# Expert selection in four groups with query tiles between the steps, first-group products in the projection, constants on SyncE

## The chip, the cores and the metric

One Trainium2 chip, all 8 cores, each running the same program on its own data with no exchange between cores. The time is device microseconds of the slowest core. 2560.12 us is the median of three runs before the change (2559.55 to 2565.43).

## What is computed

One layer of a backbone for 128 context tokens and 512 latent tokens, width 2048, in fp32. Cut to what matters here:

```
h = RMSNorm(x) * (1 + scale1) + shift1                # scale, shift from SiLU(c) @ w_ada
B, C, x_in, r, k, v, low-rank parts, gates = split(h @ w_in)
y_B: RWKV-7 time mixing, 32 heads of 64, both directions
     a  = sigmoid(a0 + ad @ a_up)                     # rate, for each direction
     kk = k * k_k, normalised per head
     kd = k * (1 + (a - 1) * k_a)
     scan over tokens with r, decay, kd, v, -kk, kk * a
x = x + gate1 * ((sigmoid(gA) * y_A + sigmoid(gB) * y_B) @ w_mix)
h2 = RMSNorm(x) * (1 + scale2) + shift2
PEER(h2), 8 heads, 16 of 16384 experts for each token and head:
     q = h2 @ w_q; s = q . sub_keys (two sets of 128 keys per head)
     top 16 of each set, their 256 sums, top 16 of them -> expert ids, softmax -> weights g
     act = gelu(h2 . u_tab[ids]); out = sum of g * act * v_tab[ids]
x = x + gate2 * out; final RMSNorm
```

## The kernel before, in words

Each core does the projections that the mixer needs for all tokens, the mixer scans, and then the rest for its own 80 tokens (64 latent, 16 context). Tensors lie with channels on the 128 partitions. The stages run one after another, each an instruction block that all engines leave together: `front`, `project`, `rwkv`, `conv_own`, `gates_own`, `mix_own`, `select_experts`. An engine executes its list in program order and waits on semaphores; DMAs are issued from queues of SyncE (SP), ScalarE and GpSimd (POOL).

**`project`** makes 48 output tiles (32 of k and v with all 640 columns, 16 of r with 192). A tile takes two weight units of 512 KB. SP loads each (`ws.load`), three raw slots deep: load n waits for VectorE's low half of unit n - 3 (`lo_done`). ScalarE makes the high half (L128), VectorE the low half (L133), TensorE does three products for each pair of pieces (L143). Beside this VectorE computes 64 late tiles of the modulation from rows of `w_ada` (L154, two operations of 2.3 us for each tile, 1 MB each, three slots, loaded by POOL in `load_late`, L579), one for each half that it makes. After the first two of these loads POOL issues the 17 constants of the mixer (`load_constants`, L773 to 790, issued at L776); they are needed at tile 8 (`mi.make`). SP also loads the own tokens, in eight parts from tile 2 on, and ScalarE squares them from tile 3 on. ScalarE copies the results of the first 32 tiles out, VectorE those of the last 16 (L706). From tile 33 (`PREP`) on the preparation of the first group of heads is mixed in, one of 10 steps for each tile: TensorE `step_pe`, ScalarE `prepare_act` one tile later, and VectorE `kk_dve` (L944) at tile 39.

**`rwkv`** works on 8 groups of two pairs of heads. At its start, for the first group, ScalarE does the rates (`rates_act`, L994), POOL the products a * kk (L1558) and rate * k (L1561) (`prepare_pool`), VectorE the tiles a, b, r (L1368 to L1370, `prepare_dve`) and then k, rkd and `e_h` (L1378 to L1381, `finish_prepare_dve`). TensorE's first transposes wait for `e_h` (`turn_pe`, L1100).

**`select_experts`** first makes 16 query tiles (two for each head): TensorE multiplies a 1 MB weight tile with h2 (`ws.product`, L1784) and the result with the keys (L2467); ScalarE copies (L2572, L2574). The weight tiles stand in a ring of 5 slots: SP loads tile n once tile n - 5 is used. VectorE ranks a head from two query tiles in five parts (`part_of`: key set 0, key set 1, pairs, places, settle, which ends in L2680). The heads are two groups of four; a group's ids and weights are turned by TensorE (`turn_picks`, L2476 and L2477), copied by VectorE (`take_ids`, L2696) and ScalarE (`take_weights`). When group 0 is turned (after query tile 11), POOL starts the gathers. There are 80 steps, 40 for each group; a step handles 2 tokens of 64 picks, 128 rows of `u_tab` and of `v_tab`, 1 MB each. In step t POOL gathers `u` and `v` into one of 4 slots: `u` waits until the step four before is scored, `v` until it is combined (L2451, L2455). TensorE spreads the tokens' h2 over the partitions in two halves (`spread_h`, L2516, L2517), VectorE multiplies and sums (L2733), ScalarE does the gelu (L2586), VectorE weighs (L2723), and TensorE adds the weighted rows of `v` (`combine`, L2526, 8 products). TensorE's order is spread t + 1, then combine t - 1. The last 4 heads are ranked in steps 0 to 19, one part for each step, and group 1 is turned in the spread of step 20.

What sets the order of work here is written out by hand: the loops over tiles and steps, and tables such as `TURN_AT`, `EXP_AT` and `part_at`.

## Time and profile before

| | |
|---|---|
| median of 3 runs | 2560.12 us |
| profiled execution | 2552.03 us |
| its slowest core (core 1), span from first to last instruction | 2549.8 us |
| its fastest core (core 5) | 2516.1 us |
| busy, core 1 | PE 91%, PEld 72%, VectorE 60%, ScalarE 32%, POOL 19% |
| bytes read from HBM, core 1 | 485.79 MB |
| `project` | from about 216 to 787 us |
| `rwkv` | from about 787 us |
| `select_experts` | from about 1963 us to the end |

Busy is the time in which an engine executes something, so a busy TensorE need not be at its peak. The granted clock is TensorE's clock as a share of full speed. The DMA share is the mean busy share of the core's 16 DMA engines. Times in the rows are microseconds from the start of the span.

### The profile page before, as it was taken

To read this page: it belongs to the slowest core of one execution; us is meant where nothing else is said; L and a number is where in the kernel's file an instruction comes from. 1 tells how busy PE (TensorE), PEld (TensorE's weight loads), DVE (VectorE), ACT (ScalarE), POOL (GpSimd) and SP (SyncE) were. 2 spreads that over 40 slices of the span, in tenths; PEclk is the share of its full clock that TensorE was granted. 3 is DMA by queue.
4 is the path that set the end of the run, shared out by engine and by line. 5 is a ranking of instruction groups with operands and counts; after the bars stand their busy time and mean duration, and the time that the engine had idled before them with its cause. 6 is when DMAs were issued, how large, how long until landed. Compare 5 with 4: busy or idle time off the path is not lost. (4 is left out here: it accounts for less than half of the span.)

```text
span 2549.8 us, 57925 instructions; the slowest of 8 cores (2516.1 to 2549.8 us)
## 1 busy us (share of the span) xinstructions
PE 2310.5 (91%) x25824; PEld 1844.1 (72%) x25824; DVE 1542.0 (60%) x2484; ACT 818.9 (32%) x1165; POOL 472.5 (19%) x473
## 2 busy tenths in 40 slices
PE   5678999999996999999999988999888999999998
PEld 2458999999995888888888887865556944444444
DVE  4874888888745546446456453467775686444444
ACT  3232122332342544435435431257654111000001
POOL 0011000111002422422422430000000132232321
PEclk8788999999998999999999997878999999999998
DMA  8867778788652011011011031898985799999996
GB/s 266 256 214 244 258 250 262 255 290 297 225 180 75 15 39 51 4 49 49 5 51 49 6 117 62 273 307 282 313 277 209 262 315 335 343 335 332 341 337 214
DMA packets 142551, 512.74 MB, mean 201 GB/s; under 512 B 19312, under 2 KB 35024, under 8 KB 105696
## 3 DMA queue, kind: packets, MB, share of 16 engines
q1 hardware_dynamic: 99856, 249.16, 29.5%
q0 software_dynamic: 33712, 239.69, 28.5%
q10 hardware_dynamic: 8736, 20.21, 2.1%
q8 instruction: 204, 3.34, 0.5%
q14 instruction: 43, 0.35, 0.1%
HBM read 485.79 MB, written 23.22 MB: 200 GB/s over the span
## 5 line engine op out<-in xcount | busy, mean ns | idle before, releaser
L2733 DVE CUSTOM_DVE_ANT_0 e_prod<-e_u,e_h_ps 128x1024 f32<-128x1024 f32 x160 | 195.3, 1221 | 249.9 <-DMA e_u<-in_u_tab,e_ids 220.4
L143 PE MATMUL kvr_ps<-h_hi,kvr_w_hi 128*128 128x320 f32 (+1 forms) x1280 | 310.0, 307 | 14.1 <-DVE kvr_w_lo L133 14.1
L143 PE MATMUL kvr_ps<-h_lo,kvr_w_hi 128*128 128x320 f32 (+1 forms) x1280 | 307.0, 305 | 0.0
L143 PE MATMUL kvr_ps<-h_hi,kvr_w_lo 128*128 128x320 f32 (+1 forms) x1280 | 306.4, 305 | 0.0
L154 DVE CUSTOM_DVE_ANT_0 kvr_prod<-kvr_ada,cond_rows 128x2048 f32<-128x2048 f32 x128 | 293.7, 2294 | 16.9 <-DMA kvr_ada<-in_w_ada_rows 14.7
L2526 PE MATMUL e_o_ps<-e_v,e_act 128*80 128x512 f32 x640 | 288.0, 593 | 1.0 <-DVE e_act L2723 1.0
L1802 DVE TENSOR_TENSOR own_w_lo<-own_w,own_w_hi 128x2048 fp32r<-128x2048 f32 x88 | 200.4, 2289 | 87.8 <-ACT own_w_hi L1794 87.6
L1520 POOL TENSOR_TENSOR r_m_l<-r_m,r_masks 128x768 f32<-128x768 f32 x80 | 156.1, 1954 | 434.9 <-PE r_bank L1166 199.6
L143 PEld LDWEIGHTS kvr_ps<-h_hi,kvr_w_hi 128*128 128x128 f32 x1280 | 223.6, 191 | 15.7 <-issue 11.2
L128 ACT ACTIVATE kvr_w_hi<-kvr_w_raw 128x1024 fp32r<-128x1024 f32 x96 | 100.2, 1058 | 393.0 <-PE kvr_ps L143 335.7
L143 PEld LDWEIGHTS kvr_ps<-h_lo,kvr_w_hi 128*128 128x128 f32 x1280 | 223.8, 191 | 0.3 <-issue 0.3
L143 PEld LDWEIGHTS kvr_ps<-h_hi,kvr_w_lo 128*128 128x128 f32 x1280 | 223.6, 191 | 0.0
L1433 DVE TENSOR_TENSOR r_xt<-r_xt,r_bank 128x768 f32<-128x768 f32 x80 | 81.3, 1016 | 230.8 <-PE r_bank L1180 230.8
L1794 ACT ACTIVATE own_w_hi<-own_w 128x2048 fp32r<-128x2048 f32 x88 | 168.4, 1915 | 145.0 <-PE g_ps L1818 47.8
L2526 PEld LDWEIGHTS e_o_ps<-e_v,e_act 128*80 128x80 f32 x640 | 95.9, 150 | 146.9 <-issue 137.0
L133 DVE TENSOR_TENSOR kvr_w_lo<-kvr_w_raw,kvr_w_hi 128x1024 fp32r<-128x1024 f32 x96 | 117.2, 1233 | 112.6 <-ACT kvr_w_hi L128 112.4
L2516 PE MATMUL e_h_ps<-e_h_hi,e_pick_one 128*128 128x512 f32 x320 | 143.8, 449 | 35.0 <-DVE e_score L2733 25.3
L2586 ACT ACTIVATE e_hidden<-e_score 128x1 f32<-128x1 f32 x80 | 23.6, 295 | 449.7 <-DVE e_score L2733 449.7
L2516 PEld LDWEIGHTS e_h_ps<-e_h_hi,e_pick_one 128*128 128x128 f32 x320 | 60.1, 188 | 129.6 <-issue 83.5
L1166 PE MATMUL r_bank<-r_x,r_m_l 64*64 64x64 f32 x4160 | 145.7, 226 | 8.5 <-DVE r_x L1436 6.8
L1166 PEld LDWEIGHTS r_bank<-r_x,r_m_l 64*64 64x64 f32 x4160 | 135.5, 141 | 19.5 <-DVE r_x L1436 12.9
L1180 PE MATMUL r_bank<-r_xt,r_t_sb 64*64 64x64 f32 x4160 | 135.0, 219 | 7.4 <-ACT r_t_sb L1333 6.0
(409 smaller groups left out, 4312.2 us busy)
## 6 DMA issues: line engine op xcount, KB each, us to landing
own_w<-in_w_own SPq DMA_DIRECT2D x114, 1024.0 KB, 9.8
kvr_ada<-in_w_ada_rows POOLq DMA_DIRECT2D x63, 1024.0 KB, 7.6
kvr_w_raw<-in_w_kvr SPq DMA_DIRECT2D x96, 512.0 KB, 6.6
fr_rows<-in_w_ada_rows SPq DMA_DIRECT2D x20, 1024.0 KB, 9.3
s_kv<-kvr_out ACTq DMA_DIRECT2D x32, 416.0 KB, 8.1
fr_ada<-in_w_ada_early SPq DMA_DIRECT2D x12, 1024.0 KB, 12.7
r_kv<-s_kv SPq DMA_DIRECT2D x28, 416.0 KB, 4.0
x_in<-in_x SPq DMA_DIRECT2D x16, 320.0 KB, 11.9
```

Source lines behind the costliest of these rows:

```text
L128: act.activation(self.hi[self.part_slot[n]], self.raw[self.raw_slot[n]], ACT.Copy).then_inc(self.hi_done, 1)
L133: dve.tensor_tensor(self.lo[s], self.raw[self.raw_slot[n]], self.hi[s].bitcast(F32), ALU.subtract).then_inc(self.lo_done, 1)
L143: last = pe.matmul(out[:, bank, 0:t1 - t0], w, x[:, part * UK + k, t0:t1], start=(part == 0 and k == 0 and i == 0), stop=(part == 1 and k ...
L154: dve.tensor_tensor_reduce(prod, tile, cond_rows[:, g, :], 1.0, 0.0, ALU.mult, ALU.add, mod[:, m, g:g + 1]).then_inc(done, 1)
L1166: last = pe.matmul(pair_of(level, 0, b)[half(f), at:at + TOK], m_l[half(f), u, :], x[half(f), u, :], start=True, stop=True)
L1180: last = pe.matmul(pair_of(level, 1, b)[half(f), at:at + TOK], t_sb[half(f), u, :], xt[half(f), u, :], start=True, stop=True)
L1520: pool.tensor_tensor(m_l[:, batch(b)], m[:, batch(b)], masks[:, level, None, :].to_broadcast((P, count(b), TOK)), ALU.mult).then_inc(ml_do ...
L1794: act.activation(self.hi[:, s % self.PARTS], self.raw[self.slot[self.splits[s]]].rearrange("p n c -> p (n c)"), ACT.Copy).then_inc(self.hi ...
L1802: dve.tensor_tensor(self.lo[:, s % self.PARTS], self.raw[self.slot[self.splits[s]]].rearrange("p n c -> p (n c)"), self.hi[:, s % self.PAR ...
L2516: pe.matmul(place, pick_one[:, t % 2, :], h_hi[:, col], start=True, stop=False)
L2526: last = pe.matmul(o_ps[0:NO, c, :], act_out[:, t % 2, first:first + NO], v[:, t % SLOTS, c * 512:(c + 1) * 512], start=(t == 0), stop=(t ...
L2733: dve.tensor_tensor_reduce(prod[:], u[:, t % SLOTS, half * HALF_D:(half + 1) * HALF_D], h_ps[:, half, :], 1.0, 0.0, ALU.mult, ALU.add, sco ...
```

## The change

1. `load_constants` is issued by SP, in `project` before the weights of tile 2's turn, instead of by POOL.
2. The first group's products a * kk, a * em and rate * k are done by VectorE in tiles 43, 44 and 45 of `project` (two operations each), and the rates by ScalarE in tile 44. The product a * kk goes to a scratch place in the memory of `sg`. At the start of `rwkv` VectorE makes the b and r tiles from it (`first_products_dve`) and then k, rkd and `e_h` as before; ScalarE and POOL have nothing to do there for the first group.
3. The heads are four groups of two. A step handles 4 tokens of 32 picks, still 128 rows; there are still 80 steps, 20 for each group. Eight query tiles come before the steps, and group 0 is turned after query tile 6. Query tiles 8 to 15 come in steps 3, 7, 11, 15, 23, 27, 31 and 35: TensorE does the product when the step's first half is scored, into the place of that half, then combine t - 1, then the scores, and the second half of the next spread waits for ScalarE's copy of them. The heads 2 and 3 are ranked in steps 2 to 11, 4 and 5 in 20 to 29, 6 and 7 in 40 to 49.

```diff
--- before.py
+++ after.py
@@ -562,6 +562,8 @@
 
             sync.dma_start(bias[:], io["b_ada"]).then_inc(bias_loaded, 16)
             for r in range(N):
+                if r == 2:
+                    mi.load_constants(sync, io)
                 for slot in range(2):
                     load_weights(2 * r + 5 + slot)
                 if r - LOAD_1 in range(PARTS):
@@ -587,7 +589,6 @@
 
             for m in range(1, SLOTS):
                 load_late(m)
-            mi.load_constants(pool, io)
             for m in range(SLOTS, N_LATE):
                 load_late(m)
                 if (m - SLOTS) % 2 == 0 and (m - SLOTS) // 2 + 1 - MODULATE in range(PARTS):
@@ -648,6 +649,8 @@
                         act.wait_ge(h_stored[q], 16 * PARTS // 2)
                 if r - PREP - 1 in range(N_PREP):
                     mp.prepare_act(act, r - PREP - 1, 0)
+                if r == PREP + 11:
+                    mp.rates_act(act, 0)
                 act.wait_ge(copied, r + 1)
                 act.dma_start(result, out[:, s, 0:result.shape[-1]]).then_inc(stored[s], 16)
                 if r - SQUARE in range(PARTS):
@@ -707,6 +710,12 @@
                     last.then_inc(copied, 1)
                 if r == PREP + 6:
                     mp.kk_dve(dve, 0)
+                if r == PREP + 10:
+                    mp.first_b_dve(dve)
+                if r == PREP + 11:
+                    mp.first_a_dve(dve)
+                if r == PREP + 12:
+                    mp.first_kd_dve(dve)
 
 
 TOK = 64
@@ -770,10 +779,10 @@
         self.const_loaded, self.low_done, self.made = (nc.alloc_semaphore("mi_" + n) for n in ("const", "low", "made"))
         self.group_loaded, self.r_loaded = nc.alloc_semaphore("mi_group"), nc.alloc_semaphore("mi_r")
 
-    def load_constants(self, pool, io):
+    def load_constants(self, sync, io):
 
         half = lambda f: slice(f * TOK, (f + 1) * TOK)
-        const = lambda dst, src: pool.dma_start(dst, src).then_inc(self.const_loaded, 16)
+        const = lambda dst, src: sync.dma_start(dst, src).then_inc(self.const_loaded, 16)
         const(self.kv[:, 0], io["dirs"])
         const(self.low[:].rearrange("p k d t -> p (k d) t"), io["lora"].rearrange("n p t -> p n t"))
         for dst, src in ((self.ident, "ident"), (self.head_ones, "r_head_ones"), (self.par, "r_par"), (self.ends, "ends"),
@@ -943,6 +952,30 @@
                 dve.wait_ge(self.b_out, NS * i)
             dve.scalar_tensor_tensor(self.a_t[:, p], self.kv[:, p, 0, :], self.param(PAIRS * i + p, 0), self.root(p), ALU.mult,
                                      ALU.mult).then_inc(self.prep_dve, 1)
+
+    def first_tmp(self, p):
+
+
+        return self.sg[:].rearrange("p s n -> p (s n)")[:, p * NV:(p + 1) * NV]
+
+    def first_b_dve(self, dve):
+        self.wait_pe(dve, 0, "cum11")
+        for p in range(PAIRS):
+            self.wait_act(dve, 0, f"aa{p}")
+            self.wait_dve(dve, 0, f"kk{p}")
+            dve.tensor_tensor(self.first_tmp(p), self.aa[:, p], self.a_t[:, p], ALU.mult).then_inc(self.prep_pool, 1)
+
+    def first_a_dve(self, dve):
+        chunks = self.a_t[:].rearrange("p a (c t) -> p a c t", t=TOK)
+        for p in range(PAIRS):
+            self.wait_pool(dve, 0, f"aa_kk{p}")
+            self.wait_act(dve, 0, f"em{p}1")
+            dve.tensor_tensor(chunks[:, p], chunks[:, p], self.em[:, p, :, 1, :], ALU.mult).then_inc(self.prep_dve, 1)
+
+    def first_kd_dve(self, dve):
+        for p in range(PAIRS):
+            self.wait_act(dve, 0, f"rate{p}")
+            dve.tensor_tensor(self.aa[:, p], self.aa[:, p], self.kv[:, p, 0, :], ALU.mult).then_inc(self.prep_pool, 1)
 
     def prepare_act(self, act, k, i):
         if k == 0:
@@ -1369,6 +1402,13 @@
                 step(dve.scalar_tensor_tensor(chunks(b_t[:, p]), chunks(b_t[:, p]), -1.0, em[:, p, :, 0, :], ALU.mult, ALU.mult))
                 step(dve.tensor_tensor(r_t[:, i % 2, p], r_in[:, p], e_l[:, p], ALU.mult))
 
+        def first_products_dve(dve):
+            chunks = lambda t: t.rearrange("p (c t) -> p c t", t=TOK)
+            for p in range(PAIRS):
+                dve.scalar_tensor_tensor(chunks(b_t[:, p]), chunks(mp.first_tmp(p)), -1.0, em[:, p, :, 0, :], ALU.mult, ALU.mult
+                                         ).then_inc(prep_dve, 1)
+                dve.tensor_tensor(r_t[:, 0, p], r_in[:, p], e_l[:, p], ALU.mult).then_inc(prep_dve, 1)
+
         def finish_prepare_dve(dve, i):
 
             step = lambda instruction: instruction.then_inc(prep_dve, 1)
@@ -1595,7 +1635,6 @@
         @block.scalar
         def _(act):
             act.wait_ge(ready, READY)
-            mp.rates_act(act, 0)
             for s in range(NS):
                 turn_act(act, 0, s)
             for n in range(4):
@@ -1617,8 +1656,7 @@
             dve.memset(bonus[half(0), SLOT_A], 0.0).then_inc(ready, 1)
             dve.memset(c_q[:], 1.0).then_inc(ready, 1)
             dve.wait_ge(ready, READY)
-            for k in (7, 9):
-                prepare_dve(dve, k, 0)
+            first_products_dve(dve)
             finish_prepare_dve(dve, 0)
             for s in range(NS):
                 products_dve(dve, 0, s)
@@ -1647,8 +1685,6 @@
         @block.gpsimd
         def _(pool):
             pool.wait_ge(ready, READY)
-            for k in range(2):
-                prepare_pool(pool, k, 0)
             for i in range(N_GROUPS):
                 inverse_pool(pool, i, lambda k: prepare_pool(pool, k, i + 1) if i + 1 < N_GROUPS else None)
 
@@ -2353,7 +2389,10 @@
                                   ALU.add).then_inc(step, 1)
 
 
-GROUPS_OF_HEADS, TURN_AT, EXP_AT = 2, 11, {2: 0, 4: 1, 7: 2, 10: 3}
+GROUPS_OF_HEADS, TURN_AT, EXP_AT = 4, 6, {2: 0, 4: 1}
+FIRST_QUERIES = 8
+QUERY_AT = {3: 8, 7: 9, 11: 10, 15: 11, 23: 12, 27: 13, 31: 14, 35: 15}
+RANK_FROM = {0: 2, 20: 4, 40: 6}
 
 
 def select_experts(nc, io, ws, h2, picks, x1, gate2, y_stored):
@@ -2420,9 +2459,12 @@
 
 
         PARTS = 5
-        part_at = lambda t: (HG + t // PARTS, t % PARTS) if t < (H - HG) * PARTS else None
-        ids_at = lambda t: (t + 1) // (HG * PARTS) if t < (H - HG) * PARTS and (t + 1) % (HG * PARTS) == 0 else None
-        assert all(ids_at(g * HG * PARTS - 1) == g and g * HG * PARTS - 1 < g * NR - SLOTS for g in range(1, G))
+        part_of_step = {t0 + n: (head + n // PARTS, n % PARTS) for t0, head in RANK_FROM.items() for n in range(HG * PARTS)}
+        ids_of_step = {t0 + HG * PARTS - 1: head // HG for t0, head in RANK_FROM.items()}
+        part_at, ids_at = part_of_step.get, ids_of_step.get
+        assert all(t < g * NR - SLOTS for t, g in ids_of_step.items())
+        assert all(t < min(n for n, (head, part) in part_of_step.items() if 2 * head + part == r and part < 2)
+                   for t, r in QUERY_AT.items())
 
         @block.sync
         def _(sync):
@@ -2477,7 +2519,7 @@
                     last = pe.matmul(weights_ps(g)[rows, :], flat, of_token, start=True, stop=True)
                 last.then_inc(turned, 1)
 
-            for r in range(2 * H):
+            for r in range(FIRST_QUERIES):
                 if r >= 2:
                     pe.wait_ge(q_copied, r - 1)
                 ws.product(pe, r, q_ps(r), h2, WIDE)
@@ -2492,8 +2534,8 @@
                     last.then_inc(h_turned, 1)
                 if r == TURN_AT:
                     turn_picks(0)
-            scores_of(2 * H - 1)
-            pe.wait_ge(s_copied, 2 * H)
+            scores_of(FIRST_QUERIES - 1)
+            pe.wait_ge(s_copied, FIRST_QUERIES)
             pe.wait_ge(ids_ready, 1)
             pe.wait_ge(weights_ready, 1)
 
@@ -2501,6 +2543,8 @@
 
                 pe.wait_ge(one_ready, t + 1)
                 for half in range(2):
+                    if half and t - 1 in QUERY_AT:
+                        pe.wait_ge(s_copied, QUERY_AT[t - 1] + 1)
                     if t == 0:
                         pe.wait_ge(lo_done, 2)
                     else:
@@ -2529,9 +2573,15 @@
 
             spread_h(0)
             for t in range(STEPS):
+                if t in QUERY_AT:
+                    pe.wait_ge(scored, 2 * t + 1)
+                    ws.product(pe, QUERY_AT[t], q_ps(0), h2, WIDE)
+                    combine(t - 1)
+                    pe.wait_ge(scored, 2 * t + 2)
+                    scores_of(QUERY_AT[t])
                 if t + 1 < STEPS:
                     spread_h(t + 1)
-                if t >= 1:
+                if t >= 1 and t not in QUERY_AT:
                     combine(t - 1)
             combine(STEPS - 1)
 
@@ -2565,13 +2615,16 @@
                     last = act.activation(weights[rows, g * NR:(g + 1) * NR, j], weights_ps(g)[rows, :], ACT.Copy)
                 last.then_inc(weights_ready, 1)
 
-            for r in range(2 * H):
+            def take_query(r, place):
                 ws.wait_used(act, r + 1)
                 if r >= 2:
                     act.wait_ge(scored_keys, r - 1)
-                act.activation(q[:, r % 2, :], q_ps(r)[:, 0:NO], ACT.Copy).then_inc(q_copied, 1)
+                act.activation(q[:, r % 2, :], place[:, 0:NO], ACT.Copy).then_inc(q_copied, 1)
                 act.wait_ge(scored_keys, r + 1)
                 act.activation(scores[:, r], s_ps, ACT.Copy).then_inc(s_copied, 1)
+
+            for r in range(FIRST_QUERIES):
+                take_query(r, q_ps(r))
                 if r == 5:
                     act.wait_ge(h_turned, 1)
                     for half in range(2):
@@ -2585,6 +2638,8 @@
                 act.wait_ge(scored, 2 * t + 2)
                 act.activation(hidden[:, t:t + 1], score[:, t, 0:1], ACT.Gelu_apprx_tanh, bias=score[:, t, 1:2]
                                ).then_inc(gelu_done, 1)
+                if t in QUERY_AT:
+                    take_query(QUERY_AT[t], q_ps(0))
                 if part_at(t) and part_at(t)[1] == 3:
                     exp_of(part_at(t)[0])
                 if ids_at(t):
```

## Rows read from the trace of the kernel before

**Rows 1.** Spans of the cores, slowest core
```profile
core 1: 2549.8 us, clock 0.942
```

**Rows 2.** Timeline of VectorE, start of project: start us, us, what [idle before]
```profile
236.83 1.23 DVE L133 TENSOR_TENSOR kvr_w_lo<-kvr_w_raw,kvr_w_hi 128x1024 fp32r<-128x1024 f32 x1 [1.27 <-ACT kvr_w_hi L128]
251.65 2.29 DVE L154 CUSTOM_DVE_ANT_0 kvr_prod<-kvr_ada,cond_rows 128x2048 f32<-128x2048 f32 x1 [13.59 <-DMA kvr_ada<-in_w_ada_rows]
...
268.13 1.23 DVE L133 TENSOR_TENSOR kvr_w_lo<-kvr_w_raw,kvr_w_hi 128x1024 fp32r<-128x1024 f32 x1 [0.49 <-ACT kvr_w_hi L128]
...
275.17 1.23 DVE L133 TENSOR_TENSOR kvr_w_lo<-kvr_w_raw,kvr_w_hi 128x1024 fp32r<-128x1024 f32 x1 [1.27 <-ACT kvr_w_hi L128]
```

**Rows 3.** DMA issues, 216 to 236 us; KB each, median us to landing
```profile
kvr_ada<-in_w_ada_rows POOLq DMA_DIRECT2D x5, 1024.0 KB, 21.4
r_low<-s_lora POOLq DMA_DIRECT2D x1, 1664.0 KB, 21.2
```

**Rows 4.** Window: engines' busy us, granted clock, DMA share, GB/s
```profile
240.00:246.00 6.00, 6.00 (x43) 6.00 (x42) 0.00 (x0) 1.06 (x1) 0.00 (x0) 1.00 1.00 251
```

**Rows 5.** Timeline of TensorE, start of rwkv
```profile
803.59 0.66 PE L1100 MATMUL r_bank<-r_ident,r_b_t 128*128 128x128 f32 x2 [19.63 <-DVE r_e_h L1381]
```

**Rows 6.** Timeline of VectorE, start of rwkv
```profile
788.19 0.08 DVE L1618 MEMSET r_c_q<- 128x24 f32 x1
790.42 2.64 DVE L1368 TENSOR_TENSOR r_a_t<-r_a_t,r_em 128x832 f32<-128x832 f32 x1 [2.16 <-POOL r_b_t L1558]
...
798.81 1.01 DVE L1369 SCALAR_TENSOR_TENSOR r_b_t<-r_b_t,r_em 128x832 f32<-128x832 f32 x1
...
800.21 1.01 DVE L1378 TENSOR_TENSOR r_k_t<-r_aa,r_em 128x832 f32<-128x832 f32 x1
...
801.68 1.01 DVE L1378 TENSOR_TENSOR r_k_t<-r_aa,r_em 128x832 f32<-128x832 f32 x1
...
803.14 0.30 DVE L1381 RECIPROCAL r_e_h<-r_em 128x26 f32<-128x26 f32 x1
```

**Rows 7.** Windows of the expert steps; the last columns clock, DMA share, GB/s
```profile
2046.00:2081.00 35.00, 35.00 (x107) 17.68 (x107) 29.94 (x113) 4.58 (x10) 11.31 (x12) 1.00 0.88 287
2140.00:2160.00 20.00, 16.98 (x51) 7.76 (x50) 13.19 (x42) 4.07 (x8) 3.82 (x5) 0.91 0.99 326
2200.00:2300.00 100.00, 92.17 (x257) 40.47 (x255) 42.55 (x95) 4.71 (x16) 30.06 (x32) 1.00 0.99 337
```

**Rows 8.** Timeline of TensorE in the steps: two combines, and the turn
```profile
2057.32 3.59 PE L2526 MATMUL e_o_ps<-e_v,e_act 128*80 128x512 f32 x8
...
2062.60 3.59 PE L2526 MATMUL e_o_ps<-e_v,e_act 128*80 128x512 f32 x8
...
2152.39 0.32 PE L2476 MATMUL e_h_ps<-e_ident,t_ids_f 80*64 80x40 f32 x4 [1.75 <-DVE t_ids_f L2680]
...
2153.65 0.77 PE L2516 MATMUL e_h_ps<-e_h_hi,e_pick_one 128*128 128x512 f32 x1 [0.83 <-ACT e_weights L2565]
```

**Rows 9.** Timeline of SP, one small issue in rwkv
```profile
804.32 0.43 SPq L1662 DMA_DIRECT2D r_up<-in_w_low  x1
```

**Rows 10.** Timeline of VectorE, tiles 39 and 45 of project
```profile
737.12 2.07 DVE L944 SCALAR_TENSOR_TENSOR r_a_t<-r_kv,r_par,r_em 128x832 f32<-128x832 f32 x2
...
773.28 0.69 DVE L706 COPY kvr_out<-kvr_ps 128x192 f32<-128x192 f32 x3 [0.76 <-PE kvr_ps L143]
```

**Rows 11.** Timeline of VectorE, ends of the second and fourth head's ranking
```profile
1996.50 0.17 DVE L2680 SCALAR_TENSOR_TENSOR t_ids_f<-picks 80x16 f32<-80x16 f32 x1
...
2017.12 0.17 DVE L2680 SCALAR_TENSOR_TENSOR t_ids_f<-picks 80x16 f32<-80x16 f32 x1
```

**Rows 12.** Timeline of TensorE, one query product
```profile
2010.32 3.74 PE L1784 MATMUL e_h_ps<-h,own_w 128*128 128x128 f32 x32
```

**Rows 13.** SP's issues of query weights; duration ns, first and last start us
```profile
L1761 SPq DMA_DIRECT2D own_w<-in_w_own x11: 327/328/328, 1969.7 to 2010.3; - x11
```

**Rows 14.** Gathers of u from 2100 to 2500 us, issue to landing
```profile
DMA to landing us min/median/max: 13.3/16.0/17.4
```

## The prediction

> **What bounds the kernel now.** I read four things, in this order. First the spans of the cores: the slowest, core 1, takes 2549.8 us [rows 1]. The profiled execution took 2552.03 us, 2.2 us more than that span, and the median of the runs, 2560.12 us, is 8.1 us above it. I sum against 2552.03 and add the 8.1 at the end. Then the waits of the engines in the three places that the diff touches, and last the windows of the expert steps.
>
> *Start of the projection.* VectorE makes a low half of the weights every 7.04 us when nothing is late (268.13 to 275.17). Half 5 starts at 236.83 and half 9 at 275.17: 38.34 us for what is due after 4 x 7.04 = 28.16, and VectorE stood 13.59 us in between for a row tile of `w_ada` [rows 2]. So **10.2 us** are lost, and TensorE, which needs each half, loses them too. The late row was issued behind the 17 constants on POOL's queue; rows issued in that stretch landed 21.4 us after issue, the 1664 KB `lora` block 21.2 [rows 3]. From 240 to 246 us the DMA engines were full and moved only 251 GB/s, as the short packets of the constants went through [rows 4].
>
> *Start of the mixer.* TensorE stands 19.63 us until `e_h` is there [rows 5], while ScalarE, POOL and VectorE make rates, products and tiles of the first group one after another [rows 6].
>
> *Expert steps.* In 2200 to 2300 us, as in every window behind the first hundred, the DMA share is 0.99 and the rate 337 GB/s [rows 7]. A step gathers two tensors of 128 rows of 8 KB, 2.097 MB: 6.2 us. TensorE could do a step in 2062.60 - 2057.32 = 5.28 us [rows 8]. The steps are bound by bytes: what counts is when the gathers start and which other bytes share the engines with them.
>
> **The change, part by part.**
>
> *Constants on SP.* The 17 issues leave POOL's queue, so that row tiles 3 to 5 no longer stand behind them. Their 3.08 MB (the sizes of all 17; dirs and lora are 2.5 of it) go out after weight 8, which SP may load once half 5 is made, at 238.1. SP needs 17 x 0.43 = 7.3 us to issue them [rows 9], until 245.4, and weight 9 could be loaded from 245.1 on, so SP's own time costs 0.3 us. But the data of weight 9 stand behind 3.08 MB in SP's queue. With half of 337 GB/s, 3.08 + 0.52 MB take 21.4 us, so it is there at some 260 plus 2 for the landing, and ScalarE wants it at 263.9 (half 9 is due at 264.99). Of these 2 us of slack short packets take 6 x (337 - 251) / 337 = 1.5 [rows 4, 7]. I keep 1 us of stall: gain **9.2**; its ends are 10.2, and 0 if weight 9 is as late as the row tile was. The first own-token tile stands behind too, but ScalarE squares it beside TensorE's work.
>
> *First group in the projection.* Six VectorE products move to tiles 43 to 45, two to a tile, 2.0 us the pair. The pair at 737.12 is of that size, 2.07 us, and tile 39 kept its distance with it; in tiles 44 to 47 VectorE waits 0.76 us for TensorE before its copy and longer for ScalarE after it [rows 10]. ScalarE's two rates fall into its wait for that copy. Cost 0 behind TensorE's products; if that cover is too thin at the short tiles, 3 x 0.5 = 1.5 us. What is left at the mixer's start is b, r, b, r, k, rkd, k, rkd, `e_h`. By the starts in [rows 6] b and r take 800.21 - 798.81 = 1.40, k and rkd 1.47 and 1.46, `e_h` 0.30: together 6.03. Begun at 788.3, behind the last memset, that ends at 794.3 instead of 803.14 + 0.30 = 803.44. Gain **9.1**, for no POOL step is left in this chain. Lower end: if the first b and r cost what a product cost beside POOL (2.64 for the first a, [rows 6]), 4 us less, 5.1. TensorE still waits for `e_h` last.
>
> *Four groups.* Gathers start when the head that closes group 0 is ranked: the second instead of the fourth, 2017.12 - 1996.50 = 20.6 us sooner [rows 11]; TensorE has just ended a query product then (3.74 us each, [rows 12]). Against this stand bytes. SP issues weight tiles 5 to 15 from 1969.7 to 2010.3, each when the tile five before it is used [rows 13]. All had landed before the gathers began. Now tiles 12 to 15 and half of tile 11 are still to come, 4.7 MB: 13.9 us at 337 GB/s. The old start was late on TensorE: the first four pairs had nearly landed when the steps began, and in 2046 to 2081 the share was 0.88, 0.12 x 35 = 4.2 us of empty DMA [rows 7]. Now steps begin as the first `u` lands, and that is gone. New holes come instead. Each of 8 query tiles puts 3.7 + 0.4 us of TensorE between two steps, some 10 us instead of 6.2; two more turns hold up a spread by 1.75 + 0.83 us of waits and 0.5 of turning, 3.1 us, as one does now [rows 8]. Over four steps with a query tile TensorE needs 4 x 5.28 + 4.1 = 25.2 us, the gathers 24.9, and a weight tile 3.1 more. TensorE is never behind for long, but with four slots a delay of 4 us leaves little queued; I take 0.5 us of empty DMA for each, 4 us (ends 0 and 12). The nearest row is the old turn: 3.1 us late, and 2140 to 2160 still has 0.99 and 326 GB/s [rows 7]. Stage: -20.6 + 13.9 - 4.2 + 4 = **-6.9**, ends -10.9 and +1.1. Waits added: SP's loads of tiles 13 to 15 wait for steps, and behind them only constants of the end; ScalarE's copy of a query stands ahead of the next gelu, which has over 4 us of room; POOL waits for each group's ids, made eight steps or more ahead.
>
> The sum: -9.2 - 9.1 - 6.9 = -25.2; 2552.0 - 25.2 = 2526.8, and with 8.1 for the median 2534.9.
>
> **Rivals.** *R1, query tiles empty the queues*, 11 us instead of 4: the stage gives nothing, 2552.0 - 18.3 + 8.1 = 2541.8. For it: a query tile in every fourth step from 3 to 15, with VectorE ranking in most of them. Against: the full share beside the old turn.
>
> *R2, the constants only change whom they delay.* Weight 9 comes some 9 us late and the 9.2 is not gained: 2544.1. For it: landings of 21 us with these packets in the way [rows 3], against 2 us of slack. Against: the 1 MB row tiles leave that queue. No row shows weights behind short packets in SP's queue. The Trainium skill (DMA: Bandwidth & Descriptors, section Queues, rings and completion order) states that a DMA engine takes the descriptors of one ring in order and goes round between rings; by that rule the weights would pay for the constants ahead of them and the row tiles would not, which is this rival. Whether the trace agrees, only the changed kernel can show.
>
> *R3, the steps are bound by latency*, and this one ends slower. If a gather of `u` takes its 16.0 us from issue to landing [rows 14] whatever else is queued, each delay in the loop of four slots reaches the end: 8 x 4.1 + 2 x 3.1 + 13.9 - 20.6 = +32.3 for the stage, +14.0 with the other parts, 2574.1. It decides from a stage loss of 18.3 us on. Against it: 337 GB/s at a share of 0.99 for 400 us.
>
> *R4, half of the first two gains and none of the stage*, another wait ending last in each: 2552.0 - 9.2 + 8.1 = 2550.9; with a little more lost it is no change.
>
> **Chances.** 0.3%, 7.7 us, is about what a measurement of this kernel can tell from no change. Forecast 0.66, R1 0.13, R2 0.10, R4 0.06, R3 and what else ends slower 0.05. Faster are the forecast, R1 and R2, 0.89; same 0.06; slower 0.05. The range takes in R1 and R2 and, below, the better ends of the terms with 3 us for the spread of runs: 2526 to 2548.
>
> **What would show it.** Right: no wait of VectorE for `w_ada` near 240 and halves 7.04 us apart; TensorE's wait for `e_h` about 10.5 us; tiles 43 to 47 at their old distance; the first gather 20 us sooner after the first query product, and the first score 8 to 10 us behind it; a DMA share of 0.97 or more until the last gathers. Wrong: ScalarE waiting for weight 9 (R2); a share under 0.93 in steps 3 to 36 (R1); landings of `u` that stay at 16 us after a query tile with a falling rate (R3).

## The result, and the profile after

The changed kernel takes 2525.65 us (median of 11 runs, 2511.99 to 2540.24), the kernel before beside it 2550.52 us (11 runs, 2541.21 to 2565.43). The ratio is 0.9893, 95% interval [0.9864, 0.9922]: 1.07% of 2550.52, 27 us (20 to 35) less; the two medians are 24.9 us apart. Two later measurements of the same two kernels, on chips that are called 14 and 15 below, gave 0.9928 [0.9907, 0.9950] and 0.9935 [0.9914, 0.9956], 18 us (13 to 24) and 17 us (11 to 22). The forecast was 2534.9 in a range of 2526 to 2548; the median lies 0.35 us below that range.

The profiled execution took 2514.52 us. Its cores, by span and granted clock:

```profile
core 1: 2493.5 us, clock 0.957
core 2: 2512.7 us, clock 0.956
...
core 7: 2512.7 us, clock 0.952
```

The slowest core is now core 2, where it was core 1 with 2549.8 us [rows 1]. These two spans are 37.1 us apart, more than the change gives. The stage of the own tokens, which no line of the diff touches, shows why. First the window of that stage and of the expert stage on core 1 before (us, then busy time of PE, PEld, DVE, ACT, POOL with instructions, granted clock, DMA share, GB/s), then the same two of core 2 after:

```profile
1579.90:1963.10 383.20, 351.45 (x1529) 248.56 (x1529) 248.53 (x212) 199.71 (x140) 0.81 (x2) 0.88 0.86 280
1963.10:2532.00 568.90, 526.89 (x1855) 274.68 (x1856) 294.05 (x900) 48.84 (x138) 150.57 (x162) 0.99 0.93 318
```

```profile
1571.50:1938.50 367.00, 331.05 (x1528) 231.13 (x1528) 248.28 (x212) 199.79 (x140) 0.74 (x2) 0.95 0.89 292
1938.50:2495.50 557.00, 515.87 (x1903) 278.18 (x1904) 294.07 (x902) 57.37 (x154) 150.92 (x162) 0.98 0.95 325
```

Same 1528 or 1529 matmuls, but 383.2 us at a granted clock of 0.88 and 367.0 us at 0.95 (both means lie between TensorE's two levels, 1.2 and 2.4 GHz). As a mean of the cores this stage took 374.8 us in that one profile and 364 to 369 us in all the others, with or without the change; the profiled execution of before happened to have a low clock there (0.90 as a mean of the cores, and 0.95 in the others). So I compare stages and not spans. This table has the mean over the eight cores of each profiled execution, worked out from the first and last starts of one line per stage (projection: first to last product of the projection; gap: from there to the first transposed tile of the mixer; mixer: from there to the first product of the own tokens; own: from there to the first query product; expert: first query product to last combine):

```
kernel           projection    gap   mixer     own  expert
before               580.8    19.9   775.8   374.8   568.9
changed              575.5    10.8   780.7   364.4   557.6
c1_constants         579.1    19.9   776.6   366.1   568.4
c2_products          581.8    10.8   775.7   364.8   569.0
c3_groups            580.5    19.9   776.2   366.1   560.6
c4_spread            570.4    10.8   777.8   365.1   559.9
d0_after             575.6    10.8   778.3   365.4   558.9
d1_queries_first     577.8    10.9   777.5   367.1   569.5
d2_even              576.6    10.8   778.3   364.8   554.1
d3_lora_later        573.1    10.8   775.0   366.1   559.3
e1_spread_even       574.1    10.8   778.2   368.7   559.9
e2_spread_only       571.0    19.9   781.0   367.4   571.5
f1_both              570.8    10.8   777.2   368.0   559.3
f0_after             576.3    10.8   779.2   367.3   561.7
```

The three parts of the change stand in three columns: 5.3 us in the projection, 9.1 in the gap, 11.3 in the expert stage. In the two later profiles of the changed kernel, d0 and f0, they are 5.2, 9.1 and 10.0 and 4.5, 9.1 and 7.2 us against the same profile of before, 24.3 and 20.8 together.

**Projection.** The wait of VectorE for `w_ada` [rows 2] is gone, but a new one has come. VectorE's low halves 6 to 9 on core 2 (timeline: start, duration, engine, line, tile):

```profile
244.34 1.23 DVE L133 TENSOR_TENSOR kvr_w_lo<-kvr_w_raw,kvr_w_hi 128x1024 fp32r<-128x1024 f32 x1 [1.27 <-ACT kvr_w_hi L128]
...
251.38 1.23 DVE L133 TENSOR_TENSOR kvr_w_lo<-kvr_w_raw,kvr_w_hi 128x1024 fp32r<-128x1024 f32 x1 [1.27 <-ACT kvr_w_hi L128]
...
258.42 1.23 DVE L133 TENSOR_TENSOR kvr_w_lo<-kvr_w_raw,kvr_w_hi 128x1024 fp32r<-128x1024 f32 x1 [1.27 <-ACT kvr_w_hi L128]
...
270.75 1.23 DVE L133 TENSOR_TENSOR kvr_w_lo<-kvr_w_raw,kvr_w_hi 128x1024 fp32r<-128x1024 f32 x1 [6.57 <-ACT kvr_w_hi L128]
```

The first three stand 7.04 us apart, as forecast; half 9 then starts at 270.75, 12.33 us on, after 6.57 us of waiting for ScalarE's high half. What it waits for is in the timelines of SP's issues and of ScalarE on the same core:

```profile
238.92 0.95 SPq L785 DMA_DIRECT2D r_kv<-in_dirs  x1
239.92 0.81 SPq L785 DMA_DIRECT2D r_low<-s_lora  x1
...
244.52 5.86 SPq L785 DMA_DIRECT2D r_sel_p<-in_sel  x1
250.43 4.42 SPq L785 DMA_DIRECT2D r_sel_own<-in_sel  x1
254.89 3.03 SPq L785 DMA_DIRECT2D r_sel_c<-in_sel  x2
...
262.17 2.83 SPq L122 DMA_DIRECT2D kvr_w_raw<-in_w_kvr  x2
...
269.66 1.06 ACT L128 ACTIVATE kvr_w_hi<-kvr_w_raw 128x1024 fp32r<-128x1024 f32 x1 [11.27 <-DMA kvr_w_raw<-in_w_kvr]
```

SP began the constants at 238.92 and could issue weight 9 only at 262.17. The 17 issues took 23.2 us where I had put 7.3; the four issues of small `sel` tables alone held it for 13.3 us. On POOL's queue, before the change, the same 17 issues behind the same two blocks took 9.6 us, and none of them more than 0.81. Weight 9 itself was quick: 7.5 us from its issue to ScalarE's use. Core 2 wins most of its 5.29 us of lateness back, as its next three halves come 5.69, 5.68 and 6.16 us apart. Read the same way on all cores (what the distances of the halves are above 7.04 us, less the shorter ones that follow, against a kernel in which none is late), two cores, core 2 among them, lose about 1 us in this place and six 5.3 to 7.8, instead of 10.2 on core 1 before (7.2 to 10.2 on the eight).

**Gap.** TensorE's wait for `e_h`, which was 19.63 us [rows 5]; VectorE's first and last step ahead of it; and one pair of the products that moved, with the copies of their tiles:

```profile
784.18 0.66 PE L1133 MATMUL r_bank<-r_ident,r_b_t 128*128 128x128 f32 x2 [10.52 <-DVE r_e_h L1421]
```

```profile
777.98 1.02 DVE L1408 SCALAR_TENSOR_TENSOR r_b_t<-r_sg,r_em 128x832 f32<-128x832 f32 x1
...
783.72 0.31 DVE L1421 RECIPROCAL r_e_h<-r_em 128x26 f32<-128x26 f32 x1
```

```profile
757.62 0.69 DVE L709 COPY kvr_out<-kvr_ps 128x192 f32<-128x192 f32 x3 [0.54 <-PE kvr_ps L143]
758.22 1.95 DVE L973 TENSOR_TENSOR r_a_t<-r_a_t,r_em 128x832 f32<-128x832 f32 x2
760.09 2.35 DVE L133 TENSOR_TENSOR kvr_w_lo<-kvr_w_raw,kvr_w_hi 128x1024 fp32r<-128x1024 f32 x2
762.98 0.69 DVE L709 COPY kvr_out<-kvr_ps 128x192 f32<-128x192 f32 x3 [0.54 <-PE kvr_ps L143]
```

The pair takes 1.95 us, and the copies keep their 5.36 us (757.62 to 762.98) with 0.54 us of waiting for TensorE left before each: the work is hidden, with little room left in the tile.

**Expert stage.** The first gather and the first score of core 2, whose first query product starts at 1938.5; then three windows around the last two query tiles (they start at 2194.9 and 2221.0) and one behind them:

```profile
1973.15 1.05 POOL L2493 DMA_INDIRECT e_u<-in_u_tab,e_ids  x1 [34.09 <-DVE e_ids L2751]
...
1981.17 1.22 DVE L2788 CUSTOM_DVE_ANT_0 e_prod<-e_u,e_h_ps 128x1024 f32<-128x1024 f32 x1 [5.59 <-DMA e_u<-in_u_tab,e_ids]
```

```profile
2180.00:2200.00 20.00, 17.81 (x85) 10.57 (x84) 7.32 (x23) 1.91 (x8) 5.62 (x6) 0.91 0.95 317
2200.00:2220.00 20.00, 19.27 (x61) 9.93 (x60) 10.64 (x24) 1.45 (x5) 5.61 (x6) 1.00 0.92 303
2220.00:2240.00 20.00, 19.28 (x81) 11.45 (x80) 7.37 (x15) 1.10 (x4) 5.61 (x6) 1.00 0.93 319
2300.00:2400.00 100.00, 92.39 (x274) 42.67 (x275) 46.45 (x114) 8.56 (x24) 30.77 (x33) 0.98 0.99 338
```

The gathers start 34.6 us behind the first query product, against 55.4 on core 1 before (2018.5 - 1963.1), 20.8 us sooner (22.2 as a mean of the eight cores); the first score follows 8.0 us later. The share stays at 0.97 or more around the first six query tiles, and is low only here, around the last two: (0.05 + 0.08 + 0.07) x 20 = 4.0 us of empty DMA. TensorE is busy 19.3 of 20 us in two of the windows. My reading is that it works off what it was behind, and that with four slots the gathers wait for it; d2 below puts it to the test.

At the start of the steps more was won than I had counted. The first 62.5 us behind the first gather, on core 1 before and on core 2 after:

```profile
2018.50:2081.00 62.50, 58.85 (x265) 38.87 (x264) 39.34 (x141) 8.69 (x23) 19.88 (x21) 0.96 0.88 294
```

```profile
1973.20:2035.70 62.50, 50.78 (x212) 30.84 (x211) 38.92 (x140) 8.50 (x22) 19.76 (x21) 0.95 0.99 336
```

The DMA engines stood empty for some 0.12 x 62.5 = 7.5 us of it before and for less than 1 us after; as a mean of the eight cores, 9.6 and 0.6 us.

### The profile page after: what moved, and what is told of

Its sections match the earlier page's. It is cut to its first block and busy times, and to the rows that moved or that the text cites. A ratio compares the mean times of both kernels' runs of the same rounds, so it can differ in the third digit from the quotient of the medians.

```text
span 2512.7 us, 58056 instructions; the slowest of 8 cores (2493.3 to 2512.7 us)
## 1 busy us (share of the span) xinstructions
PE 2289.7 (91%) x25872; PEld 1836.4 (73%) x25872; DVE 1539.7 (61%) x2490; ACT 827.2 (33%) x1181; POOL 453.6 (18%) x452
## 5 line engine op out<-in xcount | busy, mean ns | idle before, releaser
L143 PE MATMUL kvr_ps<-h_hi,kvr_w_hi 128*128 128x320 f32 (+1 forms) x1280 | 308.9, 306 | 10.5 <-DVE kvr_w_lo L133 10.5
L1560 POOL TENSOR_TENSOR r_m_l<-r_m,r_masks 128x768 f32<-128x768 f32 x80 | 156.2, 1956 | 528.9 <-ACT r_m L1347 264.4
L1213 PEld LDWEIGHTS r_bank<-r_xt,r_t_sb 64*64 64x64 f32 x4160 | 127.2, 135 | 17.2 <-ACT r_t_sb L1366 11.1
```

The costliest lines, as they stand in the source:

```text
L143: last = pe.matmul(out[:, bank, 0:t1 - t0], w, x[:, part * UK + k, t0:t1], start=(part == 0 and k == 0 and i == 0), stop=(part == 1 and k ...
L1213: last = pe.matmul(pair_of(level, 1, b)[half(f), at:at + TOK], t_sb[half(f), u, :], xt[half(f), u, :], start=True, stop=True)
L1560: pool.tensor_tensor(m_l[:, batch(b)], m[:, batch(b)], masks[:, level, None, :].to_broadcast((P, count(b), TOK)), ALU.mult).then_inc(ml_do ...
```

## The experiments

Each was compared with the kernel before on its own chip. Ratios carry some 0.003 of uncertainty, so most readings are from the traces.

**c1_constants**: the kernel before, with the constants on SP alone.

```
             for r in range(N):
+                if r == 2:
+                    mi.load_constants(sync, io)
...
-            mi.load_constants(pool, io)
```

> The kernel before with one part of the change: the 17 mixer constants issued by SP ahead of weight 9. Theory (from the trace after: SP was held 23 us by these issues and weight 9 came late): VectorE's wait for w_ada near 240 us goes, and ScalarE's wait for weight 9 takes part of its place; from the start of the low half at 237 to the one at 288 us a core loses 0 to 7 us instead of the 10.2 of before. The time falls by 3 to 8 us, ratio 0.997 to 0.999. Term A as predicted: 9.2 us, ratio 0.9964. Rival R2: nothing is gained, ratio within 0.001 of 1.

Measured: 0.9955 [0.9923, 0.9988]; the interval holds both theories, and its middle, 11 us, is more than the trace of this run can account for. The trace tells more: SP is held again (on core 2 `r_sel_p` 6.48 us, `r_sel_c` 5.63), weight 9 is issued at 263.06, and half 9 comes 14.74 us behind half 8. The projection takes 579.1 us instead of 580.8 as a mean of eight cores. Cores 0 and 1 had a low clock there and pull that mean up; the other six take 576.7 us, where they took 580.4 before, 3.7 less. Two windows of core 1:

```profile
225.00:240.00 15.00, 15.00 (x91) 15.00 (x91) 12.39 (x12) 2.10 (x3) 1.59 (x3) 0.80 0.99 347
240.00:280.00 40.00, 40.00 (x246) 40.00 (x245) 29.24 (x26) 8.51 (x16) 2.64 (x5) 0.81 0.97 327
```

At a clock of 0.81 (a mean between the two levels) TensorE is busy all 40 us, halves stand 7.88 us apart, and there is no gap at half 9 (1.2 us on core 0); these two cores need 586 us.

**c2_products**: the kernel before, with the first group's rates and a, b, k products in the projection alone.

```
+                if r == PREP + 10:
+                    mp.first_b_dve(dve)
+                if r == PREP + 11:
+                    mp.first_a_dve(dve)
+                if r == PREP + 12:
+                    mp.first_kd_dve(dve)
...
-            for k in (7, 9):
-                prepare_dve(dve, k, 0)
+            first_products_dve(dve)
```

> The kernel before with one part of the change: the first group's rates and a, b, k products moved into the projection. Term B: TensorE's wait for e_h falls from 19.63 to about 10.5 us, tiles 43 to 47 keep their distance, the time falls by 9 us, ratio 0.9964. Rival (half of it, as in R4: another wait ends last): 4.5 us, ratio 0.998.

Measured: 0.9958 [0.9937, 0.9978]. TensorE waits 10.5 us for `e_h`, tiles 43 to 46 keep 5.36 us, the gap falls from 19.9 to 10.8 us and the other columns stay within 1 us, but for the own tokens, whose 374.8 us of before were drawn high. Term B holds as it stood; half of it does not.

**c3_groups**: the kernel before, with four groups and query tiles between steps alone.

```
-GROUPS_OF_HEADS, TURN_AT, EXP_AT = 2, 11, {2: 0, 4: 1, 7: 2, 10: 3}
+GROUPS_OF_HEADS, TURN_AT, EXP_AT = 4, 6, {2: 0, 4: 1}
+FIRST_QUERIES = 8
+QUERY_AT = {3: 8, 7: 9, 11: 10, 15: 11, 23: 12, 27: 13, 31: 14, 35: 15}
```

> The kernel before with one part of the change: four groups of two heads, and eight query tiles between the expert steps. Theory (from the trace after): from the first query product to the last combine 557 us instead of 569, a gain of 12 us, ratio 0.9953. Term C as predicted: 6.9 us, ratio 0.9973. Rival R1, the query tiles empty the queues: 0, ratio 1.000, with a DMA share under 0.93 in the steps with a query tile. Rival R3: 18 us slower, ratio 1.007.

Measured: 0.9969 [0.9948, 0.9989]; expert stage 560.6 us against 568.9, 8 us less and between the two theories. R1 (no gain) and R3 (18 us slower) are out.

**c4_spread**: the changed kernel, with the constants spread over four tiles: `dirs`, the two halves of `lora`, and then the small tables.

```
+                if r - 2 in range(4):
+                    mi.load_constants(sync, io, r - 2)
...
+        if turn == 0:
+            const(self.kv[:, 0], io["dirs"])
+        if turn in (1, 2):
+            k = turn - 1
+            const(self.low[:, k], io["lora"][2 * k:2 * k + 2].rearrange("n p t -> p n t"))
+        if turn < 3:
+            return
```

> The changed kernel with the constants spread over four tiles of the projection: dirs behind weights 9 and 10, one half of lora behind each of the next two pairs of weights, the small tables behind the fourth. Theory (full queue: SP was held in the small tables' issues because the 3 MB ahead of them were not yet worked off): each small table now issues in under 1 us, weight 9 is in time, the low halves stand 7.04 us apart from 237 us on, and the slowest core gains 3 to 7 us on the changed kernel, ratio to the kernel before 0.986 to 0.988 where the changed kernel has 0.9893. Rival (shape: tables of short rows are slow to issue wherever they stand): r_sel_p, r_sel_own and r_sel_c still take 3 to 6 us each on SP, a weight behind them is late again, and nothing is gained.

Measured: 0.9890 [0.9852, 0.9928], which the time alone can't tell from the changed kernel's 0.9893 (nor, on this chip, 0.9928). The halves stand 7.04 us apart on all eight cores where one was late, and the projection takes 570.4 us, 5.1 less than the changed kernel and 10.4 less than before. SP's issues on core 1, the same tables that held it for 3 to 6 us each on core 2 of the changed kernel:

```profile
299.30 0.43 SPq L785 DMA_DIRECT2D r_sel_p<-in_sel  x1
299.77 1.43 SPq L785 DMA_DIRECT2D r_sel_own<-in_sel  x1
301.24 1.20 SPq L785 DMA_DIRECT2D r_sel_c<-in_sel  x2
```

So it is not their shape alone; what stands unfinished ahead of them decides.

**d3_lora_later**: the changed kernel, with `lora` alone moved behind weights 9 and 10.

```
                 for slot in range(2):
                     load_weights(2 * r + 5 + slot)
+                if r == 2:
+                    mi.load_lora(sync, io)
...
-        const(self.low[:].rearrange("p k d t -> p (k d) t"), io["lora"].rearrange("n p t -> p n t"))
```

> The changed kernel with the 1664 KB lora block issued behind weights 9 and 10 instead of second among the constants; the 16 others stay where they are. Theory (a queue full of packets holds SP): without lora ahead of them the small tables issue in under 1 us each, SP is through by 250 us, weight 9 is in time and the low half that was 5 to 9 us late is not; the project stage is 4 to 5 us shorter, unless weight 11 behind lora is late by 1 to 3 us. Rival (tables of short rows are slow to issue wherever they stand): r_sel_p, r_sel_own and r_sel_c take 3 to 6 us each as before and weight 9 is as late.

Measured: 0.9905 [0.9885, 0.9925], projection 573.1 us, 2.5 less than d0 beside it and not the 4 to 5 that I expected. SP on core 1, from the first small table to the tiles behind `lora`, then what ScalarE and VectorE did:

```profile
235.39 0.54 SPq L787 DMA_DIRECT2D r_sel_p<-in_sel  x1
235.97 0.63 SPq L787 DMA_DIRECT2D r_sel_own<-in_sel  x1
...
244.72 2.01 SPq L122 DMA_DIRECT2D kvr_w_raw<-in_w_kvr  x2
246.78 0.83 SPq L802 DMA_DIRECT2D r_low<-s_lora  x1
247.65 1.00 SPq L554 DMA_DIRECT2D kvr_xq<-in_x_ext  x1
...
271.39 0.55 ACT L663 ACTIVATE kvr_hq<-kvr_xq 128x420 f32<-128x420 f32 x1 [13.63 <-DMA kvr_xq<-in_x_ext]
271.85 1.04 ACT L128 ACTIVATE kvr_w_hi<-kvr_w_raw 128x1024 fp32r<-128x1024 f32 x1
...
272.93 1.23 DVE L133 TENSOR_TENSOR kvr_w_lo<-kvr_w_raw,kvr_w_hi 128x1024 fp32r<-128x1024 f32 x1 [10.24 <-ACT kvr_w_hi L128]
```

The 16 other constants now take 14.3 us of SP (230.39 to 244.68) and weight 9 is in time. The theory of a full queue holds: with the one 1664 KB block gone from ahead of them, the same tables issue in a fraction of the time. Whether bytes, packets or descriptors fill the queue, no run separates. But another half is late, the next one, and by as much (it starts 12 to 16 us behind the half before it on each core): not for weight 11, as I had allowed for, but for the first own-token tile, issued behind `lora` at 247.65. ScalarE waits 13.63 us for it with the split of the next weight behind that wait in its own order. The landings of this core, 225 to 285 us (issues: KB each, median us from issue to landing):

```profile
kvr_ada<-in_w_ada_rows POOLq DMA_DIRECT2D x8, 1024.0 KB, 9.2
kvr_w_raw<-in_w_kvr SPq DMA_DIRECT2D x7, 512.0 KB, 9.1
...
r_low<-s_lora SPq DMA_DIRECT2D x1, 1664.0 KB, 21.4
...
kvr_xq<-in_x_ext SPq DMA_DIRECT2D x3, 210.0 KB, 16.4
```

The row tiles on POOL's queue land in 9.2 us beside `lora`; the three that were issued behind it on one queue before the change took 21.4 to 25.0 (21.4 is also the median of all five in [rows 3], of which two stood ahead of it). That is the order of a queue that the Trainium skill (DMA: Bandwidth & Descriptors, section Queues, rings and completion order) states: in order within one ring, in turn between rings. The trace agrees, with 9.2 us on the other queue and 23.7 us from issue to use (247.65 to 271.39) for the tile behind `lora`.

How much of weight 9's lateness was the hold and how much the bytes ahead can be estimated from this. In d3 `lora` landed at 268.2 (246.8 + 21.4) and the own-token tile behind it at 271.4, 3.2 us later. On core 2 of the changed kernel `lora` landed at 259.9 and the table `r_sel_p` behind it at 261.6. With SP free, weight 9 would by that have been there at some 265, where ScalarE wanted it at 264.4 and used it at 269.66. So the hold cost most, and the bytes alone would have cost about 1 us; no run shows this case.

**e2_spread_only**: the kernel before, with the spread constants of c4 and nothing else.

> The kernel before with the 17 constants (lora in two halves) spread over four tiles on SP, and no other part of the change. Theory (the 10.2 us of term A are all to be had once nothing stands behind 3 MB): low halves 7.04 us apart on every core, project stage 570 us instead of 581, time 10 us less, ratio 0.996. Rival (row tiles of w_ada are late for another reason than the constants): VectorE still waits for w_ada near 240 us and the stage stays over 575.

Measured: projection 571.0 us against 580.8, halves 7.04 us apart and no wait for `w_ada`: 9.8 us, all that term A could be. By time 0.9977 [0.9949, 1.0004]: inconclusive, the interval holds the 0.996 expected and no change. In this profile the mixer and the expert stage took 781.0 and 571.5 us, 5.2 and 2.6 more than before, though the edit touches neither.

**d1_queries_first** and **d2_even**, beside **d0_after**, the changed kernel itself on their chip.

```
-FIRST_QUERIES = 8
-QUERY_AT = {3: 8, 7: 9, 11: 10, 15: 11, 23: 12, 27: 13, 31: 14, 35: 15}
+FIRST_QUERIES = 16
+QUERY_AT = {}
```

```
+QUERY_AT = {3: 8, 8: 9, 13: 10, 18: 11, 23: 12, 29: 13, 35: 14, 41: 15}
```

> The changed kernel itself, beside its variants on one chip. Expected: ratio to the kernel before 0.989 within 0.003; from the first query product to the last combine 557 to 561 us; one low half of the projection 5 to 9 us late on each core.

Measured: 0.9928 [0.9907, 0.9950]; expert stage 558.9 us, projection 575.6; half 9 is 11.5 to 16.5 us behind half 8.

> The changed kernel with all 16 query tiles ahead of the steps again; four groups stay, so the gathers still start 34 us after the first query product. Theory (the steps of before were held by TensorE's late start as much as by the first gather): the queue is worked off before TensorE comes to the first step, and from the first query product to the last combine it takes 567 to 570 us, as before the change: 9 to 11 us slower than the changed kernel, ratio to it 1.004. Rival (the earlier gathers alone bring the gain, the place of the query tiles costs only the 4.2 us of the old hole): 562 us, ratio to the changed kernel 1.0017. Rival R1 (query tiles between steps empty the queues): faster than the changed kernel.

Measured: 0.9960 [0.9944, 0.9976] and an expert stage of 569.5 us, as before the change, though the gathers start as early as in the changed kernel (34.3 us). Windows of core 0, whose first combine comes at 2007.8:

```profile
1970.00:1990.00 20.00, 18.16 (x163) 17.93 (x162) 0.00 (x0) 1.98 (x10) 0.00 (x0) 1.00 1.00 334
1990.00:2000.00 10.00, 8.22 (x44) 7.10 (x44) 1.23 (x2) 1.95 (x4) 0.00 (x0) 0.83 0.70 233
2000.00:2008.00 8.00, 5.88 (x17) 4.01 (x18) 7.61 (x34) 0.59 (x2) 0.93 (x1) 0.80 0.38 131
2008.00:2020.00 12.00, 12.00 (x37) 5.92 (x36) 10.98 (x37) 3.37 (x5) 3.90 (x4) 0.99 0.50 178
```

All four pairs are in their slots by 1998.6, and from 1990 to 2020 the DMA engines stand 3.0 + 5.0 + 6.0 = 14 us empty, until TensorE is through its query tiles and the first steps. In this kernel the earlier gathers alone are worth nothing; with the query tiles between the steps they are worth 10.6 us.

> The changed kernel with the eight query tiles five or six steps apart (3, 8, 13, 18, 23, 29, 35, 41) instead of four, with a gap. Theory (TensorE falls behind from step 23 to 35, which is the share of 0.92 to 0.95 seen from 2180 to 2240 us): the share stays at 0.98 or more and the stage from first query product to last combine is 2 to 4 us shorter, 554 to 556 us on cores that had 557 to 559. Rival (the hole only moves, or is one of the bytes of the last weight tiles): the stage is within 1 us of the changed kernel's.

Measured: 0.9899 [0.9880, 0.9918], expert stage 554.1 us, 4.8 less than d0 on the same chip. Its windows on core 2, to be read against those of the changed kernel above:

```profile
2180.00:2200.00 20.00, 20.00 (x82) 11.82 (x81) 8.02 (x18) 0.88 (x3) 7.49 (x8) 1.00 1.00 343
2200.00:2220.00 20.00, 19.28 (x62) 9.97 (x62) 7.98 (x18) 1.40 (x5) 5.62 (x6) 1.00 1.00 342
2220.00:2240.00 20.00, 19.86 (x78) 10.88 (x77) 11.45 (x42) 1.12 (x4) 5.61 (x6) 1.00 0.99 334
```

The hole is gone and did not move.

**e1_spread_even**, **f1_both** (one kernel, c4 and d2 together, measured twice, both times on chip 15) and **f0_after**, the changed kernel, beside f1.

> The changed kernel with both repairs: the constants spread over four tiles of the projection, and the query tiles five or six steps apart. Theory (the two are in stages that don't touch): low halves 7.04 us apart, project stage 570 us and expert stage 554 us where the changed kernel has 575.5 and 558; 9 to 10 us less than the changed kernel, ratio to the kernel before 0.986. Rival: the one gain hides the other, ratio 0.989 to 0.990 as for each alone.

Measured: 0.9872 [0.9842, 0.9902]. On six cores the projection takes 571 to 573 us; cores 0 and 1 had halves 7.88 us apart again and needed 583. The expert stage took 559.9 us and not 554: the share was full, but in windows of 80 us and more this chip moved 335 GB/s as a mean of three cores, against 337 in d2 on chip 14, which is 3 of the 6 us.

> The same kernel as e1_spread_even, beside the changed kernel on one chip. Theory (in e1 the expert stage took 560 us and not 554 because that chip moved 335 GB/s at a full share): against the changed kernel of the same call the project stage is 5 us shorter and the expert stage 4 to 5 us shorter, the time 8 to 10 us less; ratio to the kernel before 0.985 to 0.987. Rival (even query tiles lose their gain once the constants are spread): the expert stage is within 1 us of the changed kernel's, the time 5 us less.

Measured: 0.9877 [0.9853, 0.9901]; projection 570.8 us, expert stage 559.3.

> The changed kernel itself, on the chip of f1_both. Expected: ratio to the kernel before 0.989 to 0.993, project stage 575 us, expert stage 557 to 560 us at 337 GB/s, longer by up to 1% where the chip moves less.

Measured: 0.9935 [0.9914, 0.9956]; 576.3 and 561.7 us. Side by side the two repairs give 5.5 us in the projection and 2.4 in the expert stage; the even tiles gave half of what d2 had shown. From 2180 to 2240 the share of f1 is 0.99 to 1.00 and that of f0 0.91 to 0.95, so the hole is filled there too. It was smaller to begin with: between the first 62.5 us and the last gather, the mean of the eight cores has 8.4 us of empty DMA in f0 and 4.4 in f1, but 10.3 in d0 and 4.6 in d2. The rest, 1 to 2 us, is open. By ratio f1 is 0.6% below the changed kernel. By ratio to the kernel before, it and e1, the same kernel, are the lowest measured here, though by their intervals they can't be told from c4 and d2 alone.

## Why the prediction was right or wrong

The direction and the places were right: faster, each part in its own stage. The gain of 25.2 us is close to what the stages give together (5.3 + 9.1 + 11.3 = 25.7) and lies within the first interval (20 to 35), but above those of the two later measurements (13 to 24 and 11 to 22). That the sum came out near is luck: two of the three terms were mis-sized in opposite directions, 9.2 and 6.9 forecast, 5.3 and 11.3 measured. And the range missed by its base.

**The base.** I took the median 8.1 us above the profiled execution, from three runs. Over 11 runs the kernel before has 2550.52 us, 1.5 below it. With the forecast gain that gives 2525.3, beside 2525.65 measured. The step that failed is "with 8.1 for the median": for the spread of runs I had left 3 us, and those three runs were 9.6 us off. The profile of before was itself no typical draw, with 10 us of low clock in the stage of the own tokens.

**Constants on SP: 9.2 forecast, 5.3 measured in the changed kernel, 1.7 in c1 (3.7 on the six cores of it that were not at 0.81).** The wait for `w_ada` went as said. The step that failed is "SP needs 17 x 0.43 = 7.3 us": it took 23.2. I had seen to the bytes ahead of weight 9 and not that SP may be unable to issue at all while so much stands in its queue. [rows 9] had only an issue with little ahead of it. R2 named the right victim and another way: weight 9 was used 7.5 us after its issue, but it was issued 17 us late. What it lost is 5.3 to 7.8 of R2's 9 us on six cores and about 1 us on two. The other half of the step, the data at 260 plus 2 for the landing, was near: `lora` landed at 259.9 and `r_sel_p` behind it at 261.6 on core 2. A second step was wrong as well and did not show in the changed kernel: "the first own-token tile stands behind too, but ScalarE squares it beside TensorE's work". ScalarE's order has the next weight behind that square, and d3 paid for it in full. The upper end of 10.2 was right: c4 and e2 get 10.4 and 9.8.

**First group in the projection: 9.1 forecast, 9.1 measured.** The wait for `e_h` is 10.52 us (10.5 forecast), b to `e_h` takes 784.03 - 777.98 = 6.05 us (6.03 forecast), and tiles 43 to 46 keep their distance at no cost.

**Four groups: 6.9 forecast, 11.3 measured (8 to 11 over the runs, each against an unchanged expert stage on its chip).** The start was right: 20.8 us sooner (20.6). The bytes nearly: behind the first gather the changed kernel moves 173.22 MB against 168.05, 5.2 MB or 15.3 us at 337 GB/s (13.9). The new hole was right in size, 4.0 us on core 2 (4), and not in place: not a little behind each query tile but all around the last two, in steps 31 to 36, where TensorE is behind; "TensorE is never behind for long" did not hold, as d2 shows, which fills the hole by spacing the tiles alone. The term that failed is "the old start was late on TensorE ... 4.2 us": I counted the empty DMA only from 2046 to 2081 [rows 7], and only on core 1. From the first gather on it was 7.5 us there and 9.6 as a mean of the cores, and of this 0.6 us is left. Over the eight cores the parts then are 22.2 us for the sooner start and 9.0 for the old hole, against 15.3 for the bytes and 5.3 for more empty DMA later in the steps: 10.6 us, where 11.3 was measured. d1, which has the late start and the early gathers, is 10.6 us slower than d0 and has 15.5 us of empty DMA there as a mean. R1's sign, a share under 0.93, did appear, in steps 31 to 36 (0.92 here, down to 0.78 in d0), but not its price: 5.3 us more empty DMA instead of 11, and a full share beside the first six tiles. R3 is refuted by the gain itself; `u` lands in 15.5 us at the median, 16.0 before, at a rate of 338 GB/s.

Open stays the mixer. It took 775.0 to 781.0 us in all kernels, 775.8 before, and 780.7, 778.3 and 779.2 in the three profiles of the changed kernel; that is 2.5 to 5 us more, and would be part of the difference between what the stages give (24.3 and 20.8 us in d0 and f0) and the times (18 and 17). But e2, with nothing changed there, has 781.0, the two first profiles have a granted clock of 0.94 to 0.96 in it, and nothing was tried on it.

## What to carry to other kernels

Moving loads to another queue moves their cost to whoever stands behind them, and that includes the issuing engine, which may be held for long (SP 23.2 us here, where POOL had needed 9.6); split 3 MB of constants into portions between the regular loads, each small against the slack of the next load. Starting transfers sooner was worth nothing here while their consumer still started late, since a ring of slots fills and then stands idle: move the consumer's other work behind the start, and space it no closer than the slack per step pays off. For a forecast in microseconds, three runs are too few for a base; state the gain apart from it.

## What the runs showed of the hardware that was not expected

- An issue on SP is not of fixed price: `r_sel_p`, 16 KB, took 0.43 to 1.46 us on the cores of c4 and 0.43 to 0.56 in d3, and 5.05 to 6.97 us behind `dirs` and `lora` together (2.5 MB) in the changed kernel and c1. On POOL's queue, behind the same two blocks in the kernel before, it took 0.58 to 0.60.
- A full DMA share is not one rate: the gathers ran at 337 GB/s on chip 14 (d2) and at 335 on chip 15 (e1), at shares of 0.99 on both, some 3 us in this stage. Rate divided by share, as a mean of the eight cores, is 341 to 342 in all eight profiles of chip 14 and 338 in all four of chip 15.
- At a granted clock of 0.81 the two first cores of a chip made halves 7.88 us apart instead of 7.04 (c1 and e1), and in c1 the weight that was late by 4 to 10 us elsewhere cost them 0 and 1.2 us.
